# QKV projection of a hybrid transformer trunk, rewritten as seven products of halves

## The chip, the cores and the metric

The kernel runs on one core of a Trainium2 chip. The metric is the device time of one execution in microseconds. Three runs of the kernel before took 2496.66, 2497.51 and 2498.68 us; their median is 2497.51 us. A profiled execution of its own gives the trace that is read below.

The core has five engines that run their own instruction lists and meet only at semaphores: TensorE (PE, matmuls and transposes, results in PSUM), VectorE (DVE), ScalarE (ACT), GpSimd (POOL, which works on SBUF alone here) and SyncE (SP, which here issues nearly all DMAs).

## The reference, cut to what matters

Two layers (DEPTH = 2) act on h of 1024 tokens x 1024 features, float32. Each layer does:

```
hn  = rmsnorm(h)
qkv = hn @ w_qkv                    # 1024 x 1024 times 1024 x 2304
aq, ak, av, bq, bk, bv = split(qkv) # columns 0:512, 640, 768, 1280, 1792, 2304
ya = sliding_window_attention(rope(rmsnorm(aq)), rope(rmsnorm(ak)), av)   # group A
yb = chunked_attention(rmsnorm(bq), rmsnorm(bk), bv)                      # group B
h += concat(ya, yb) @ w_o
h += conv_gated_mlp(rmsnorm(h))
h += (p @ w_proj) * sigmoid(rmsnorm(h) @ w_gate)
```

The norm of q and k is over the 64 features of each head; rope turns the first 16 of them, in group A alone. The change concerns the second line and what hangs on it directly.

## The kernel before

Every large product is done in three passes: each float32 operand is split into a high part (rounded to the matmul's fp32r format) and a low part (the rest), and TensorE adds high x high, high x low and low x high (`products`, L2175). ScalarE writes high parts (a copy that rounds), VectorE or GpSimd the low parts (whole minus high).

The projection of one layer: h is transposed by TensorE, 64 blocks of 128 x 128 through PSUM, into `xT` (8 k tiles of 128 features, high and low, 1024 tokens); the attention norm's gain is multiplied in here, its 1/rms only when results leave PSUM. The 2304 columns are taken in six chunks of 384 (`QC`). A chunk's weights come in four slots, each two k tiles (128 partitions x 768 values, 384 KB). For a slot SP loads `w_raw` (two buffers), ScalarE writes the high part into `w_hl` (two buffers; `high`, L1072), GpSimd the low part (`low`, L882), and TensorE runs it against all eight token tiles, one PSUM bank each (`row`, L2183). ScalarE and GpSimd work on the full 1024 columns of the buffer. When a chunk is full, ScalarE copies each bank to `qkv` with the token's 1/rms and squares it into `sq` (two buffers); VectorE reduces the squares of each head (L1666). The last chunk holds values only, so it has no squares; under it the reciprocal roots of all heads are refined (`refine`, L1605) and head 0's q (VectorE) and k (GpSimd) are scaled. GpSimd rotates q and k of group A, two token tiles in each of the chunks 2 to 5 (`rotate`, L895). Behind the last rows TensorE transposes head 0's q and k for group B (`entry_fills`).

Group B then runs head by head, eight token tiles each (`attend`): scores on TensorE, bias and maximum on VectorE (`add_bias`), exponentials on ScalarE, transposes of the probabilities and products with the values on TensorE. Behind the first items of a head TensorE transposes the next head's k and q (`fill`), which GpSimd has scaled (`copies`). Group A and the output projection follow, then the gated MLP and the gate, whose products are already written as seven products of halves (and are not touched).

At the start of a layer (`qkv_entry`) the transposes of h, the high and low parts of `xT` and the first rows are interleaved, while ScalarE and VectorE square four token tiles each for the norm. In layer 0 all this waits for the loads of h, four of 1 MB, with the first two weight slots between them.

## Time and profile before

| | before |
|---|---|
| median of 3 runs | 2497.51 us |
| profiled execution | 2496.49 us |
| its span (first to last instruction) | 2494.7 us |
| granted TensorE clock | 0.999 of full |
| TensorE busy | 2460.4 us, 99% |
| VectorE, ScalarE, GpSimd busy | 1348.7, 1263.3, 1034.8 us |
| HBM traffic | 90 GB/s over the span |

Busy times are unions of the instructions' spans; issuing a DMA or waiting is not busy. The chain of waits goes back from the last instruction, at each step to what released it. A group of instructions has a line of the kernel, an engine, the tiles written and read, the count, the busy time and the mean duration of one. A time line has start and duration in microseconds and, in brackets, the idle time before and what ended it.

### The profile page before, as it was taken

How to read it: one execution, taken by the hardware profiler on the slowest of the kernel's cores; microseconds unless marked ns; L12 is line 12 of the kernel's file. 1: busy time of each engine (PE TensorE's matmuls, PEld its weight loads, DVE VectorE, ACT ScalarE, POOL GpSimd, SP SyncE). 2: the span in 40 equal slices, each digit the busy share in tenths (PEclk: the TensorE clock that was granted, in tenths of full speed). 3: DMA queues.
4: the chain of work that ended last, by engine and by line, in shares of the span. 5: the costliest groups of instructions: out<-in, count | busy, mean ns of one | idle time of the engine just before them, and what ended most of it. 6: DMA issues, size and time to landing. Idle time of an engine off the chain costs nothing.

```text
span 2494.7 us, 37383 instructions
## 1 busy us (share of the span) xinstructions
PE 2460.4 (99%) x12992; PEld 2150.7 (86%) x12992; DVE 1348.7 (54%) x1876; ACT 1263.3 (51%) x1966; POOL 1034.8 (41%) x783
## 2 busy tenths in 40 slices
PE   8999999999999999999999999999999999999999
PEld 8999998878888888888899999988788888888887
DVE  3114664376656668873341146733856656778732
ACT  4335773465555554344353467734655555533342
POOL 3455241158788850001224442412578878400011
PEclk9999999999999999999999999999999999999999
DMA  4112000313333358431111120003133243573312
GB/s 166 45 51 55 20 15 26 118 51 109 111 95 109 94 172 294 124 109 43 45 39 45 50 53 28 10 26 127 48 112 109 80 125 110 183 268 123 99 46 84
DMA packets 187901, 225.61 MB, mean 90 GB/s; under 512 B 16112, under 2 KB 118896, under 8 KB 187792
## 3 DMA queue, kind: packets, MB, share of 16 engines
q1 hardware_dynamic: 187200, 221.69, 28.1%
q0 software_dynamic: 592, 2.46, 0.3%
q8 instruction: 69, 1.13, 0.2%
q14 instruction: 40, 0.33, 0.0%
HBM read 169.08 MB, written 55.36 MB: 90 GB/s over the span
## 4 chain that ended last, share of the span: by engine, by line
PE 86%; DVE 5%; ACT 4%; issue 3%; POOL 1%; DMA 0%; ACTq 0%; DVEq 0%; POOLq 0%; SPq 0%
PE ps L2179 10%; PE ps L2181 10%; PE ps L2180 10%; PE ps L2637 10%; PE ps L2639 10%; PE ps L2640 10%; PE ps L2663 6%; PE ps L2661 6%; PE ps L2662 6%; PE ps L2413 3%; PE ps L2402 1%; PE ps L2374 1%; PE ps L2506 1%; PE ps L2331 1%; PE ps L2473 1%
## 5 line engine op out<-in xcount | busy, mean ns | idle before, releaser
L885 POOL TENSOR_TENSOR w_hl<-w_raw,w_hl 128x1024 fp32r<-128x1024 f32 x84 | 203.1, 2418 | 989.5 <-ACT w_hl L1076 989.5
L2179 PE MATMUL ps<-w_hl,xT 128*128 128x384 f32 (+1 forms) x1280 | 460.1, 359 | 3.1 <-POOL w_hl L885 1.0
L2181 PE MATMUL ps<-w_hl,xT 128*128 128x384 f32 (+1 forms) x1280 | 456.3, 356 | 0.0
L2180 PE MATMUL ps<-w_hl,xT 128*128 128x384 f32 (+1 forms) x1280 | 456.0, 356 | 0.0
L1076 ACT ACTIVATE w_hl<-w_raw 128x1024 fp32r<-128x1024 f32 x84 | 89.1, 1060 | 430.5 <-PE ps L2181 404.7
L2179 PEld LDWEIGHTS ps<-w_hl,xT 128*128 128x128 f32 x1280 | 240.3, 188 | 24.4 <-issue 2.5
L2181 PEld LDWEIGHTS ps<-w_hl,xT 128*128 128x128 f32 x1280 | 240.2, 188 | 20.2
L2180 PEld LDWEIGHTS ps<-w_hl,xT 128*128 128x128 f32 x1280 | 240.4, 188 | 19.1
L2009 DVE SCALAR_TENSOR_TENSOR ps<-c_up,ccols,ps 128x1023 f32<-128x1023 f32 x84 | 107.8, 1283 | 142.3 <-ACT ps L1430 142.3
L1666 DVE TENSOR_REDUCE q_sum<-sq 128x384 f32 x80 | 44.2, 553 | 251.4 <-ACT sq L1138 251.4
L1988 DVE TENSOR_TENSOR c_up<-ps,kept 128x512 f32<-128x512 f32 x126 | 86.6, 689 | 125.1 <-ACT kept L1389 69.4
L2661 PE MATMUL ps<-bd_two,ad 128*128 128x512 f32 x392 | 152.5, 389 | 0.0
L2662 PE MATMUL ps<-bd_two,ad 128*128 128x512 f32 x392 | 152.5, 389 | 0.0
L2663 PE MATMUL ps<-bd_two,ad 128*128 128x512 f32 x392 | 152.5, 389 | 0.0
L1465 ACT ACTIVATE ad<-ad_raw 128x1024 fp32r<-128x1024 f32 x84 | 82.8, 986 | 108.4 <-DMA ad_raw<-v_rows 105.9
L2637 PE MATMUL ps<-x_four,ring_three 128*128 128x512 f32 x336 | 131.3, 391 | 3.9 <-POOL ring_three L1013 3.9
L2637 PE MATMUL ps<-x_four,ring_four 128*128 128x512 f32 x336 | 131.1, 390 | 1.5 <-ACT kept L1389 1.5
L1013 POOL TENSOR_TENSOR ring_four<-t_sum,ring_four 128x512 fp32r<-128x512 f32 x82 | 115.9, 1413 | 37.8 <-ACT ring_four L1316 36.8
L2640 PE MATMUL ps<-x_four,ring_four 128*128 128x512 f32 x336 | 130.8, 389 | 0.0
L2640 PE MATMUL ps<-x_four,ring_three 128*128 128x512 f32 x336 | 130.8, 389 | 0.0
L2639 PE MATMUL ps<-x_four,ring_three 128*128 128x512 f32 x336 | 130.7, 389 | 0.0
L2639 PE MATMUL ps<-x_four,ring_four 128*128 128x512 f32 x336 | 130.7, 389 | 0.0
(292 smaller groups left out, 6087.1 us busy)
## 6 DMA issues: line engine op xcount, KB each, us to landing
ad_raw<-v_rows SPq DMA_DIRECT2D x70, 512.0 KB, 3.7
raw_a<-in_w_up SPq DMA_DIRECT2D x44, 512.0 KB, 5.0
raw_g<-in_w_up SPq DMA_DIRECT2D x44, 512.0 KB, 5.3
...
w_raw<-in_w_qkv SPq DMA_DIRECT2D x48, 384.0 KB, 3.2
...
```

The costliest lines, as they stand in the source:

```text
L885: nc.gpsimd.tensor_tensor(w_hl[:, slot % 2, 1, :], w_raw[:, slot % 2, :], w_hl[:, slot % 2, 0, :].bitcast(F), ALU.subtract) \
L1013: nc.gpsimd.tensor_tensor(at[:, 1, :].rearrange("p (k n) -> p k n", k=4), weight_of(u - 1 if p < 0 else u, abs(p)), at[:, 0, :].bitcast(F) ...
L2009: nc.vector.scalar_tensor_tensor(out=at[:, 1:], in0=src[:, :SEQ - 1], scalar=ccols[:, ds(L * (8 * FT) + m + 2 * FT, 1)], in1=at[:, 1:], op ...
L2179: nc.tensor.matmul(dst, lhs[:, k, 0, cols], wh, start=first, stop=False)
L2180: nc.tensor.matmul(dst, lhs[:, k, 0, cols], wl, start=False, stop=False)
L2181: return nc.tensor.matmul(dst, lhs[:, k, 1, cols], wh, start=False, stop=last)
L2637: nc.tensor.matmul(dst, wh, xs[:, 0, k], stop=False, skip_group_check=True, start=k == 0 and (q in (1, 2, 5) or (v, q) == (UNITS - 1, 4)))
L2639: nc.tensor.matmul(dst, wh, xs[:, 1, k], start=False, stop=False, skip_group_check=True)
L2640: mm = nc.tensor.matmul(dst, wl, xs[:, 0, k], start=False, stop=k == 3, skip_group_check=True)
L2661: nc.tensor.matmul(d_bank(n, t), xh[:, e, cols], wh[:, e], start=k == 0 and e == 0, stop=False)
L2662: nc.tensor.matmul(d_bank(n, t), xh[:, e, cols], wl[:, e], start=False, stop=False)
L2663: mm = nc.tensor.matmul(d_bank(n, t), xl[:, e, cols], wh[:, e], start=False, stop=k == STEPS_OF - 1)
```

## The change

The projection is done as Strassen's seven products. h's transpose is divided into four quarters: A11 and A12 are tokens 0 to 511 with features 0 to 511 and 512 to 1023, A21 and A22 the other tokens. The weights are divided likewise into B11 to B22, halves of 512 features by 1152 columns; the results C11 to C22 are 512 tokens by 1152 columns. A product takes one quarter or a sum or difference of two quarters of A, and the same of B. Each product is taken in three chunks of 384 columns, so there are 21 steps (m) a layer, each of two slots (42 a layer), each slot two k tiles against four token tiles. Products come in the order 3, 5, 7, 4, 1, 2, 6. A step uses four PSUM banks, the next step the other four.

Where a product takes two weight quarters, SP loads two blocks of 384 KB and GpSimd adds or subtracts them (`qkv_sum`) before the high part; low parts and sums work on 768 columns. Raw buffers are three for the first block and two for the second. The transposed h is kept whole (`x_keep`); VectorE makes the input sums and low parts of the next product, ScalarE the high parts, in a ring of three; the two sums for product 6 are made on GpSimd. A bank is written to its first target by ScalarE (`first_writes`) and added to the others by VectorE (`q_add`). Squares are taken from `qkv` once a block is final. The reciprocal roots are made in two parts, after steps 18 and 19; the last step's adds are interleaved with the start of group B. The rotations move to GpSimd's list behind the copies of heads 1 to 4 of group B, and the values' layout copies on SP behind the last bias load. The load of the bias table moves from GpSimd's DMA queue to SP's, and the fill of `w_raw` with zeros goes.

The diff, cut to its core, its indentation shortened; after the constants come SP's list, GpSimd's (three pieces and the order of the calls), ScalarE's (start of a layer, main loop, squares), VectorE's (adds, the wait of an input sum, the rest of a step, main loop, start of group B) and TensorE's (start of a layer, a row, main loop). On ScalarE the wait for the norm's factors (`s_rstd_ready`) stands between `norm_root(0)` and the main loop.

```diff
-SLOTS = QCHUNKS * 4 + 8 + 10
-ENTRY_FILLS = {5: (0, 1), 6: (2,), 7: (3,)}
-RAW_DMAS = 16 * (SLOTS // 2)
+Q_ORDER = (3, 5, 7, 4, 1, 2, 6)
+Q_WEIGHTS = {3: ("B12", "B22"), 5: ("B22",), 7: ("B21", "B22"), 4: ("B21", "B11"), 1: ("B11", "B22"),
+             2: ("B11",), 6: ("B11", "B12")}
+Q_MINUS = (3, 4)
+Q_INPUTS = {5: ("A11", "A12", 1), 7: ("A12", "A22", -1), 1: ("A11", "A22", 1), 2: ("A21", "A22", 1),
+            6: ("A21", "A11", -1)}
+Q_FIRST = {3: (("C12", 1), ("C22", 1)), 5: (("C11", -1),), 4: (("C21", 1),)}
+Q_ADDS = {5: (("C12", 1),), 7: (("C11", 1),), 4: (("C11", 1),), 1: (("C11", 1), ("C22", 1)),
+          2: (("C21", 1), ("C22", -1)), 6: (("C22", 1),)}
+Q_FINAL = {5: "C12", 1: "C11", 2: "C21", 6: "C22"}
+Q_CHUNKS = QCHUNKS // 2
+QSTEPS = 7 * Q_CHUNKS
+O0 = 2 * QSTEPS
+SLOTS = O0 + 8 + 10
...
+names, n = Q_WEIGHTS[q_product(slot // 2)], q_twos(slot)
+if len(names) == 2:
+    if L * Q_TWO + n >= 2:
+        sp.wait_ge(s_w_sum, L * Q_TWO + n - 1)
+    sp.dma_start(other_raw(slot).rearrange("p (k n) -> p k n", k=2), qkv_block(L, slot, names[1])) \
+        .then_inc(other_loaded[slot % 2], 16)
+sp.wait_ge(s_w_low_ready, L * SLOTS + (slot + 1 if slot < 2 else slot))
+sp.dma_start(one_raw(slot).rearrange("p (k n) -> p k n", k=2), qkv_block(L, slot, names[0])) \
+    .then_inc(one_loaded[slot % 3], 16)
...
+def qkv_sum(slot):
+    names = Q_WEIGHTS[q_product(slot // 2)]
+    if len(names) == 2:
+        n = q_twos(slot)
+        pool.wait_ge(one_loaded[slot % 3], L * (RAW_DMAS if slot % 3 < 2 else ONE_DMAS) + 16 * (slot // 3 + 1))
+        pool.wait_ge(other_loaded[slot % 2], L * (8 * Q_TWO) + 16 * (n // 2 + 1))
+        nc.gpsimd.tensor_tensor(one_raw(slot), one_raw(slot), other_raw(slot),
+                                ALU.subtract if q_product(slot // 2) in Q_MINUS else ALU.add) \
+            .then_inc(s_w_sum, 1)
...
-for slot in range(9):
-    low(slot)
+qkv_sum(0)
+qkv_sum(1)
+for slot in range(O0):
+    qkv_low(slot)
     if slot in between:
         between[slot]()
...
+if slot in (O0 - 10, O0 - 6):
+    input_sum(12 if slot == O0 - 10 else 13)
+if slot + 2 < O0:
+    qkv_sum(slot + 2)
...
+for hd in range(B_HEADS):
+    copies(hd)
+    if hd == 0:
+        low(O0)
+    if 1 <= hd <= TT // 2:
+        rotate(2 * hd - 2)
+        rotate(2 * hd - 1)
+    if hd == TT // 2:
+        pool.wait_ge(s_rope_step, L * 2 * TT + (2 * TT + C_ROPE))
+        nc.gpsimd.memset(v_chunks[:, :, :, HD:A_VALUES], 1.0).then_inc(s_v_set, 1)
...
+first_keep(0)
+first_keep(2)
+qkv_high(L, 1)
+first_keep(4)
+first_keep(6)
+square_tile(0)
+first_keep(8)
+qkv_high(L, 2)
+square_tile(1)
+first_keep(10)
+square_tile(2)
+first_keep(12)
+first_keep(14)
+square_tile(3)
 norm_root(0)
...
+for m in range(1, QSTEPS - 1):
+    qkv_high(L, 2 * m + 1)
+    first_writes(m - 1)
+    head_squares(m - 1)
+    if m == QSTEPS - 2:
+        act.wait_ge(s_q_mean_ready, L * 2 + 1)
+        nc.scalar.activation(q_rstd[:, :, 0:24], q_sum[:, :, 0:24], ACT.Sqrt).then_inc(s_q_rms_ready, 1)
+    qkv_high(L, 2 * m + 2)
+    if m % 3 and m < QSTEPS - 3:
+        input_high(2 * (m // 3 + 1) + m % 3 - 1)
+qkv_high(L, O0 - 1)
+head_squares(QSTEPS - 2)
...
+def head_squares(m):
+    if q_normed(m):
+        for t in range(4):
+            n = q_squares(m) + t
+            act.wait_ge(s_q_added, L * Q_SUMS + (q_adds(m) + t + 1))
+            act.wait_ge(s_head_sums, L * Q_SQUARES + (n + 1))
+            nc.scalar.activation(sq[:, n % 2, :], q_out(Q_FINAL[q_product(m)], m, t), ACT.Square) \
+                .then_inc(s_q_squared, 1)
...
+def q_add(m, target, t):
+    name, sign = Q_ADDS[q_product(m)][target]
+    if q_product(m) in Q_FIRST:
+        dve.wait_ge(s_q_copied, L * Q_COPIES + (q_copies(m) + t + 1))
+    else:
+        step_row(m, t)
+    nc.vector.scalar_tensor_tensor(out=q_out(name, m, t), in0=q_bank(m, t)[:, 0:QC],
+                                   scalar=q_rstd_of(name, sign, t), in1=q_out(name, m, t),
+                                   op0=ALU.mult, op1=ALU.add).then_inc(s_q_added, 1)
...
+one, other, sign = Q_INPUTS[Q_ORDER[i // 2]]
+if i % 2:
+    dve.wait_ge(s_w_used, L * SLOTS + (6 * (i // 2 - 1) + 4 + 1 + C_USED))
...
+def step_rest(m):
+    for t in range(4):
+        if len(Q_ADDS.get(q_product(m), ())) > 1:
+            q_add(m, 1, t)
+        if q_normed(m):
+            head_sum(m, t)
...
+for m in range(1, QSTEPS):
+    step_adds(m - 1)
+    i = 2 * (m // 3 + 1)
+    made = i < 14 and Q_ORDER[i // 2] in Q_INPUTS and Q_ORDER[i // 2] != 6
+    if m % 3 == 0 and m > 1:
+        input_low(2 * (m // 3) + 1)
+    if m % 3 == 1 and made:
+        input_sum(i)
+    if m < QSTEPS - 1:
+        step_rest(m - 1)
+    if m % 3 == 1 and i < 14:
+        input_low(i)
+    if m % 3 == 2 and made:
+        input_sum(i + 1)
+    if m == QSTEPS - 2:
+        dve.wait_ge(s_head_sums, L * Q_SQUARES + (Q_SQUARES - 4 + C_SUMS))
+        q_mean(0, slice(0, 24))
+        q_refined(0, slice(0, 24))
...
+dve.wait_ge(s_q_added, L * Q_SUMS + q_adds(QSTEPS - 3))
+dve.wait_ge(s_q_copied, L * Q_COPIES + Q_COPIES)
+for f in range(4):
     fill_low(0, f, True)
-add_bias(0)
-fill_low(0, 3, True)
-for n in range(1, LEAD_S):
+    q_add(QSTEPS - 1, 0, f)
+for n in range(LEAD_S):
     add_bias(n)
+q_refined(1, slice(24, QK_HEADS))
...
 slot_ready(0)
-rows(0, 0, 1, 2, 3)
-pe.wait_ge(x_loaded[2], 16)
-pe.wait_ge(x_loaded[3], 16)
-for m in range(TT, TT + 4):
-    transposes(m)
+pe.wait_ge(s_xlow, L * XFILLS + 2)
+for t in range(4):
+    pe.wait_ge(s_gate_added, L * 2 * TT + (C_GATE - 3 + t))
+    q_row(0, 0, t)
+    transposes(4 + t)
 slot_ready(1)
+pe.wait_ge(s_xlow, L * XFILLS + 4)
+pe.wait_ge(h_loaded[2], 16)
+pe.wait_ge(h_loaded[3], 16)
 for t in range(4):
-    rows(1, t)
-    transposes(TT + 4 + t)
-rows(0, 4, 5, 6, 7)
-rows(1, 4, 5, 6, 7)
-row_chunk(0, 0, 0, QC, lambda t: None, s_qkv_full, (2, 3))
+    q_row(0, 1, t)
+    transposes(8 + 2 * t)
+    transposes(9 + 2 * t)
...
+def q_row(m, kp, t):
+    pair = input_ring(2 * (m // Q_CHUNKS) + kp)
+    for kk in range(2):
+        mm = products(q_bank(m, t)[:, 0:QC], pair, t, kk, w_hl[:, kp], kk, QC,
+                      kp == 0 and kk == 0, kp == 1 and kk == 1)
+    if kp and t < 3:
+        mm.then_inc(s_q_full, 1)
+    if t == 3:
+        mm.then_inc(s_w_used, 1)
...
+for m in range(1, QSTEPS):
+    for kp in range(2):
+        slot_ready(2 * m + kp)
+        if m % Q_CHUNKS == 0:
+            pe.wait_ge(s_xlow, L * XFILLS + input_number(2 * (m // Q_CHUNKS) + kp))
```

## Rows read from the trace of the kernel before

**Rows 1.** Page: busy us (share) xinstructions of each engine; chain by engine.
```profile
PE 2460.4 (99%) x12992; PEld 2150.7 (86%) x12992; DVE 1348.7 (54%) x1876; ACT 1263.3 (51%) x1966; POOL 1034.8 (41%) x783
...
PE 86%; DVE 5%; ACT 4%; issue 3%; POOL 1%; DMA 0%; ACTq 0%; DVEq 0%; POOLq 0%; SPq 0%
```

**Rows 2.** Waits of TensorE: waited for, us in total, times, longest.
```profile
PE ps L2264 <- DMA h<-in_x: 8.5, 2, 6.7
```

**Rows 3.** Windows: us, busy (xcount) PE PEld DVE ACT POOL, clock, DMA share, GB/s.
```profile
60.00:90.00 30.00, 30.00 (x175) 30.00 (x174) 4.42 (x8) 12.45 (x20) 9.15 (x4) 1.00 0.14 40
```

**Rows 4.** Instructions of GpSimd lines: count, ns min/median/max, first and last start, forms.
```profile
L885 POOL TENSOR_TENSOR w_hl<-w_raw,w_hl x84: 2347/2394/3385, 9.1 to 2468.9; 128x1024 fp32r<-128x1024 f32 x84
...
L1013 POOL TENSOR_TENSOR ring_four<-raw_a,ring_four x40: 1277/1296/2302, 535.5 to 2128.1; 128x512 fp32r<-128x512 f32 x40
```

**Rows 5.** Groups by line and form: count, busy us, mean ns, idle before.
```profile
L1076 ACT ACTIVATE w_hl<-w_raw 128x1024 fp32r<-128x1024 f32 x84 | 89.1, 1060 | 430.5 <-PE ps L2181 404.7 <-PE ps L2663 18.9 <-DMA w_raw<-in_w_qkv 4.4
...
L2066 DVE TENSOR_TENSOR ad<-ad_raw,ad 128x1024 fp32r<-128x1024 f32 x70 | 85.3, 1219 | 22.6 <-ACT ad L1465 22.6
...
L1649 DVE SCALAR_TENSOR_TENSOR xT<-ps,ncols,xT 128x512 fp32r<-128x512 f32 x64 | 44.8, 746 | 54.6 <-ACT xT L1102 54.4
L1666 DVE TENSOR_REDUCE q_sum<-sq 128x384 f32 x80 | 44.2, 553 | 251.4 <-ACT sq L1138 251.4
```

**Rows 6.** Time line of ScalarE, last chunk's copies: start, us, instruction, count.
```profile
213.11 2.20 ACT L1164 ACTIVATE qkv<-ps,h_rstd 128x384 f32<-128x384 f32 x4
```

**Rows 7.** Time lines of GpSimd and VectorE near 1240 us.
```profile
1239.72 2.41 POOL L885 TENSOR_TENSOR w_hl<-w_raw,w_hl 128x1024 fp32r<-128x1024 f32 x1 [8.48 <-ACT w_hl L1076]
...
1240.61 2.07 DVE L2157 TENSOR_TENSOR gate_s<-gate_s,pp 128x512 f32<-128x512 f32 x1 [40.22 <-ACT gate_s L1586]
...
1243.32 0.69 DVE L2157 TENSOR_TENSOR gate_s<-gate_s,pp 128x512 f32<-128x512 f32 x1
```

**Rows 8.** Chain in the first 60 us; time line of TensorE at 14.5 us.
```profile
3.11 7.33 DMA h<-in_x
...
21.76 0.44 PE ps L2264 x4
...
14.53 0.42 PE L2179 MATMUL ps<-w_hl,xT 128*128 128x384 f32 x1
```

**Rows 9.** DMA issues on the page; then the first 30 us: GB/s, issues.
```profile
w_raw<-in_w_qkv SPq DMA_DIRECT2D x48, 384.0 KB, 3.2
...
GB/s 0 0 84 112 110 371 426 416 384 402 355 426 396 377 396 415 426 388 415 426 410 354 309 330 373 293 0 0 0 22 0 0 0 0 0 0 0 0 0 0
...
w_raw<-in_w_qkv SPq DMA_DIRECT2D x4, 384.0 KB, 6.4
```

**Rows 10.** Time lines of ScalarE and VectorE, layer 1, norm before the projection.
```profile
1273.83 1.06 ACT L1085 ACTIVATE junk<-h 128x1024 f32<-128x1024 f32 x1
...
1275.94 1.28 ACT L1067 ACT_TABLE_LOAD   x1
...
1279.06 0.17 DVE L1626 COPY h_rstd<-h_rms 128x8 f32<-128x8 f32 x1
```

**Rows 11.** Time lines of VectorE, TensorE and ScalarE, from projection to group B.
```profile
188.31 1.65 DVE L1610 RECIPROCAL q_rstd<-q_rstd 128x240 f32<-128x240 f32 x1 [0.47 <-ACT q_rstd L1150]
...
220.38 0.70 PE L2374 MATMUL ps<-ks,qs 128*128 128x128 f32 x4
...
221.34 0.39 ACT L1202 ACTIVATE probs<-scores,neg_max 128x128 f32<-128x128 f32 x1
...
224.05 1.04 PE L2331 MATMUL ps<-ident,k_nat 128*128 128x128 f32 x8
...
239.75 1.04 PE L2331 MATMUL ps<-ident,k_nat 128*128 128x128 f32 x8
```

**Rows 12.** Time line of GpSimd: one rotation, first and last instruction.
```profile
197.49 1.72 POOL L902 TENSOR_TENSOR qkv<-qkv,gains_a 128x512 f32 x2
...
201.27 0.35 POOL L917 TENSOR_TENSOR qkv<-rope 128x80 f32 x1
```

More of the change, by code:

```diff
@@ L58 @@
 A_QDONE, LOWS = 2 + A_UNITS - 1, B_FILLS + 4
-O0 = QCHUNKS * 4
 P0 = O0 + 8
@@ L637, in trunk @@
         s_stored = sem("stored")
-        x_loaded = [sem(f"x_loaded{j}") for j in range(TT // 2)]
         h_loaded = [sem(f"h_loaded{j}") for j in range(TT // 2)]
@@ L689, in tiled @@
                     return src.rearrange("a (k p) n -> p (a k) n", p=P)
-                for j in range(0 if L else 2, 4):
-                    load(j, 0, 0, rows2(j, QC), tiled(w_qkv[ds(L, 1), 256 * j:256 * j + 256, 0:QC]))
-                with sp.Fori(1, QCHUNKS) as i:
-                    for j in range(4):
-                        load(j, 4, i, rows2(j, QC),
-                             tiled(w_qkv[ds(L, 1), 256 * j:256 * j + 256, ds(i * QC, QC)]))
+                for slot in range(0 if L else 2, O0):
+                    load_qkv(L, slot)
                 def load_o(j):
@@ L1092, in norm_root, with x_high @@
                     nc.scalar.activation(h_rms[:, tiles], h_mean[:, tiles], ACT.Sqrt).then_inc(s_rms_ready, 1)
-                def x_high(first, gain, between={}, order=ENTRY, bank=entry_bank):
-                    for n, (k, half) in enumerate(order):
+                def x_high(first, gain, between={}):
+                    for n, (k, half) in enumerate(ENTRY):
                         act.wait_ge(s_xfill, L * XFILLS + (first + n + 1))
@@ L1100, in x_high @@
                         rows = slice(half * HALF, (half + 1) * HALF)
-                        dst, src = (xT[:, k, 0, rows], bank(n)) if gain is not None else (entry_rows(n, 0), entry_copied(n))
+                        dst, src = (xT[:, k, 0, rows], entry_bank(n)) if gain is not None else (entry_rows(n, 0), entry_copied(n))
                         nc.scalar.activation(dst, src, ACT.Copy, scale=scale).then_inc(s_xhigh, 1)
@@ L1637, in norm_squares, with x_low @@
                     dve.wait_ge(s_squares_v, L * TT + (base + TT // 2))
-                def x_low(first, gain, order=ENTRY, bank=entry_bank):
-                    for n, (k, half) in enumerate(order):
+                def x_low(first, gain):
+                    for n, (k, half) in enumerate(ENTRY):
                         dve.wait_ge(s_xhigh, L * XFILLS + (first + n + 1))
@@ L2267, in transposes @@
                             last.then_inc(s_xfill, 1)
-                    def rows(j, *tiles):
-                        for t in tiles:
-                            if t < 4:
-                                pe.wait_ge(s_xlow, L * XFILLS + max(t + 1, 2 * j + 2))
-                            else:
-                                pe.wait_ge(s_xlow, L * XFILLS + (TT + t + 1))
-                            if j == 0:
-                                copied_row(0, t)
-                            row(0, QC, j, t, s_qkv_full)
@@ new lines, in entry_fill @@
+                def entry_fill(f):
+                    x, half, b = fills(0)[f]
+                    pe.wait_ge(s_q_added, L * Q_SUMS + (q_adds(QSTEPS - 2) + f + 1))
+                    if half == 0:
+                        if x == "q":
+                            pe.wait_ge(s_q0_ready, L + 1)
+                        else:
+                            pe.wait_ge(s_kn_ready, L * 10 + 1)
+                    src = q_nat[:, b] if x == "q" else k_nat[:, b]
+                    for t in range(4):
+                        done = nc.tensor.transpose(fill_bank(0, f, True)[:, t * P:(t + 1) * P],
+                                                   src[:, 4 * half + t].rearrange("p a d -> p (a d)"), ident[:, :])
+                    done.then_inc(s_fill_ready, 1)
```

466 lines of the change are left out of this document (315 added, 151 removed).

## The prediction

> **What bounds the kernel now.** Read first the page's busy times and its chain by engine [rows 1]: TensorE is busy 99% of the span and makes 86% of the chain; the others are idle about half the time. Then TensorE's waits [rows 2]: its whole idle time is 2494.7 - 2460.4 = 34 us, and the largest piece, 8.5 us, is the first load. So time falls only if TensorE issues less, and each microsecond in which it newly waits is added in full. Then a window inside the projection [rows 3]: TensorE is busy for all of 30 us with 175 matmuls of 384 columns, so one costs 30 / 175 = 0.1714 us, at a granted clock of 1.00 (the 2.4 GHz level). VectorE, ScalarE and GpSimd work 4.4, 12.5 and 9.2 us of the 30. Before, a slot of weights (two k tiles) feeds eight token tiles: 8 x 6 x 0.1714 = 8.2 us. After, it feeds four: 4.1 us. The question is who can follow.
>
> **What is removed.** A layer's projection has 8 token tiles x 8 k x 6 chunks x 3 = 1152 matmuls; after, 7 products x 3 chunks x 4 tiles x 4 k x 3 = 1008 of the same width. 2 x 144 x 0.1714 = 49.4 us less on TensorE; the 64 transposes a layer stay. The loops fix this count.
>
> **The loop of a slot.** A step is one product of one chunk: two slots, 8.23 us. Steps are m = 0 to 20, slots 2m and 2m+1; "T" is the time since TensorE ended step m-1. For each slot TensorE releases a buffer, ScalarE makes the high part, GpSimd the low part. The shape 128x768 has no row: for GpSimd it lies between 1.30 (128x512) and 2.39 (128x1024), I take 1.85, the middle [rows 4]; for ScalarE between the 0.55 of a 384 copy and 1.06, I take 0.85 [rows 5, 6]. With hand-overs: 0.2 + 0.85 + 0.1 + 1.85 + 0.1 = 3.1 us of the 4.1, so a high part may come 1.0 us late at no cost; beyond that TensorE stands. Five of seven products also need a sum on GpSimd: low + sum = 3.7 of 4.1 us. It fits, with 0.4 to spare.
>
> **ScalarE held up in mid-stage (each layer).** Its program puts the copies and squares of step m-1 between the two high parts of step m. Copies cost 0.55, VectorE's adds 0.58 (between a 384 reduce, 0.55, and a 512 add, 0.75), its sums of two 128x1024 tensors 1.22 [rows 5, 6]. The buffer of squares has two places, so square 3 waits for the second reduce.
> - m = 4 (product 5): first high ends T 0.95, four copies T 3.1, adds T 3.9, then VectorE makes an input sum (5.1) before it reduces; square 3 ends T 6.75, the second high part 7.6, low 9.5, due at 8.23: 1.3 us.
> - m = 5: its input sum first waits for the release of the step's own first slot (T 4.1), and the reduces stand behind it: 1.7 us.
> - m = 14 (product 1): the same wait, then second adds and reduces in turn: input sum T 5.5, add and reduce 6.7, again 7.8, square 3 at 8.3, high 9.2, low 11.1, due 8.23: 2.9 us.
> - m = 12 and 6: an input's low part stands behind four adds that wait for four copies; it ends near T 5.1, wanted at 4.1: 1.2 and, with TensorE already late, 0.5 us.
> These 7.6 us count in full, since TensorE has nothing else then. They are 3 if the two engines overlap better than my serial sum, 9 if worse. TensorE's own new wait, for a bank's adds of two steps back, is met by then.
>
> **VectorE against GpSimd.** A low part runs from 1239.72 to 1242.13; a VectorE product of two SBUF tensors, begun at 1240.61, takes 2.07 us in place of 0.69 and ends 0.55 after GpSimd [rows 7]; the slowest low part took 3.39 [rows 4]. The new input sums and input low parts have both operands in SBUF: nine of them (1.22 each, 11 us) fall in slots 12 to 29, where GpSimd has 18 x 0.4 = 7 us to spare. I add 1.4 a layer; bounds 0 (they fall into its gaps) and 5 (most do not). Mid-stage: 7.6 + 1.4 = 9 a layer, 18 in all, bounds 6 and 28.
> The Trainium skill, page "SBUF — State Buffer", section "Who interferes with whom", makes it a lock: a VectorE instruction with two SBUF inputs and a GpSimd instruction that reads SBUF contend, and the second waits out the whole first. The pair above agrees, with its 0.55 us after GpSimd's end. If the two shared the port instead, this 1.4 would go.
>
> **Start of layer 0.** Before, the second h load landed at 3.11 + 7.33 = 10.44 and the first product ran at 14.53 [rows 8]. The queue moves some 400 GB/s there [rows 9]. Now each of the first two slots loads two blocks of 384 KB between the h loads, 768 KB more, so slot 1's last block lands near 13.4 in place of 11.4; and GpSimd sums slots 0 and 1 before the low part of slot 0: 15.3, then 17.1. First product +2.6. By then four banks are transposed, before eight: 4 x 0.44 = +1.8 [rows 8]. Slot 1's low part stands behind slot 2's sum, whose loads follow the constants: +2.5 (0 to 3).
> Then the norm. Step 0 with its twelve transposes is 8 x 1.03 + 12 x 0.44 = 13.5 us, and the fourth slot is wanted at 13.5 + 4.1 = 17.6 after the first product. Its high part now stands behind ScalarE's wait for the norm's factors; before, two were made ahead of that wait. ScalarE's last square ends about 14.8 (twelve high parts and keeps of 0.65, two weight parts, four squares of 1.2). In layer 1, square to factors took 1279.23 - 1273.83 = 5.4 us [rows 10]; less the square itself (1.2) and a weight part no longer there (1.0), plus a negation (0.2): factors at 18.2, high and low 21.1: 3.5 us, and 0.9 as eight copies then precede the next high part. Layer 0 has no table load (1.3) there: 2.2 + 0.9.
> Layer 0: 2.6 + 1.8 + 2.5 + 3.1 = 10.0 (4 to 14). Layer 1: 4.4 (0 to 7); its first two sums (3.7 us) lie under the gate's last rows, without which they would be added. The fill of w_raw goes, and the bias table's load moves from GpSimd's queue to the end of SP's constants; nobody waits for it before group B.
>
> **Into group B.** Before, a last chunk of 33 us, values only, hid the QK factors; now they end in steps 19 and 20. VectorE, in order after step 19: the rest of the refine (its reciprocal took 1.65 us for 240) [rows 11], to 1.4; four adds 2.3; head 0's q 1.2; four reduces 2.2; small work 2.3; four fill low parts, each with a last add, 5.3: done at 14.7, when TensorE ended at 8.2 + 4 x 0.4 = 9.8. Before, the first exponential ran 221.34 - 220.38 = 1.0 us after TensorE went on to the scores, now about 5.5; head 1's fill came 3.7 after (224.05), and now waits for a second refine and GpSimd's copy, about 10. From 4.5 and 6.3 I take 5.5 a layer, 11 in all (4 to 16: 2 if the small work overlaps, 8 with two lock waits).
> The rotations cost 201.62 - 197.49 = 4.1 us each on GpSimd [rows 12]; two fall in each of four heads of 239.75 - 224.05 = 15.7 us [rows 11], which leaves 7.5 for a head's copies: hidden; if not, each head waits for the excess. On SP the value loads move behind the last bias load, still a head and more ahead of their use: nothing.
>
> **Sum.** -49.4 + 10.0 + 4.4 + 18 + 11 = -6.0. The profiled execution took 2496.5 (span 2494.7), so 2490.5; the median is 1.0 above that execution: 2491.5. With all lower bounds, 4 + 0 + 6 + 4 = 14: -35, 2462; with all upper, 14 + 7 + 28 + 16 = 65: +16, 2513.
>
> **Rivals.** (a) Most of the gain stays: the new work finds gaps, 15 to 30 us are lost, 2463 to 2478, say 2471. For it: all helpers are half idle [rows 1]; against it: the waits above come from the order of instructions, not from load. (b) Slower: the ring of raw weights is the bound. A block is asked for when the low part three slots back is done; three slots then take landing + 7.6 us of GpSimd work, against 12.3 on TensorE: it decides from a landing of 4.7 us. Landings were 3.2, but 6.4 with full queues [rows 9], and loads rise from 24 to 72 a layer. At 6.4 a slot is 0.55 late; over 30 slots with sums and two layers +33, 2525; at 5.2, +10, 2501.5. Against it: a DMA share of 0.14 [rows 3]. (c) Starts and ramps at their upper bounds: 37 for 25.4, 2503.
>
> **Chances.** Forecast 0.50, its own range 2482 to 2502; (a) 0.22; (b) 0.18; (c) 0.10. No change is within 0.2%, 5 us, about what a measurement here can tell. Faster: 0.25 of the forecast and all of (a), 0.47. Slower: (b), 0.06 of (c), 0.05 of the forecast: 0.29. The rest, 0.24, is the same. Range 2466 to 2516, a tenth beyond either end.
>
> **What would show it.** Matmuls down by 288; TensorE's idle time up from 34 us to about 78; its waits naming GpSimd's low part of w_hl at slots 3, 10, 12 and 30 of each layer, 1 to 4 us each; the first product at about 17; the first exponential 4 to 6 us after the last fill. Gaps at every slot with a sum would mean (b); idle time under 60 us, (a); a head of group B much over 15.7 us, that the rotations are not hidden.

## The result, and the profile after

The kernel after takes 2504.78 us (median of 10 runs, 2502.08 to 2506.71) against 2497.57 us (10 runs, 2496.43 to 2498.68) on the same chip: a ratio of 1.0028, 95% interval 1.0018 to 1.0038. It is slower by 0.28% where the forecast was 0.24% faster. The profiled execution took 2506.71 us, the slowest of the ten; its mean granted clock is 0.992 (0.999 before).

The page: span, busy times, TensorE and its clock in 40 slices, the chain by engine. To compare with [rows 1].

```profile
span 2504.9 us, 36613 instructions
...
PE 2433.6 (97%) x12704; PEld 2116.9 (85%) x12704; DVE 1521.4 (61%) x2114; ACT 1293.0 (52%) x2020; POOL 1212.2 (48%) x881
...
PE   7998999999999999999989999999999999999999
...
PEclk9999999999999999999989999999999999999999
...
PE 77%; DVE 7%; issue 6%; POOL 4%; ACT 4%; DMA 1%; SPq 0%; ACTq 0%; POOLq 0%; DVEq 0%
```

The 288 matmuls are gone, as planned: 12704 for 12992. But TensorE's busy time fell by 2460.4 - 2433.6 = 26.8 us only, not by 49.4, and its idle time rose from 34.3 to 2504.9 - 2433.6 = 71.3 us. Whom it waits for (us in total, times, longest; to compare with [rows 2]):

```profile
PE ps L2554 <- POOL w_hl L1051: 16.2, 10, 3.8
PE ps L2634 <- DMA h<-in_x: 9.4, 2, 6.8
PE ps L2554 <- DVE xv L1998: 6.6, 6, 2.1
PE ps L2768 <- DVE qs L2091: 5.6, 3, 2.2
PE ps L2725 <- POOL k_nat L1034: 5.3, 2, 2.8
...
PE ps L2554 <- issue: 3.7, 1, 3.7
...
PE ps L2554 <- DVE x_keep L1918: 1.5, 1, 1.5
```

Next the windows of both layers' projections; the column to read is the clock, behind POOL's busy time. In [rows 3] it was 1.00.

```profile
15.00:60.00 45.00, 38.32 (x210) 37.05 (x211) 22.70 (x30) 25.96 (x47) 25.62 (x17) 0.96 0.61 194
...
140.00:150.00 10.00, 8.79 (x42) 8.82 (x43) 5.70 (x9) 1.70 (x4) 6.22 (x3) 0.83 0.37 111
220.00:260.00 40.00, 33.85 (x250) 32.11 (x251) 24.65 (x65) 27.30 (x62) 29.29 (x41) 0.87 0.10 31
1250.00:1290.00 40.00, 33.18 (x179) 31.04 (x178) 28.01 (x45) 25.21 (x42) 14.72 (x8) 0.86 0.21 59
1290.00:1320.00 30.00, 29.25 (x163) 28.93 (x162) 11.98 (x13) 19.47 (x35) 12.67 (x8) 0.96 0.36 106
1320.00:1460.00 140.00, 134.04 (x765) 131.53 (x764) 99.39 (x155) 60.26 (x97) 117.27 (x59) 1.00 0.53 152
1460.00:1500.00 40.00, 34.29 (x249) 32.30 (x248) 25.91 (x64) 27.95 (x62) 27.25 (x40) 0.87 0.09 27
```

What is missing to 1.00, times the length of the window, is time lost: 1.8 + 1.7 + 5.2 + 5.6 + 1.2 + 5.2 = 20.7 us, in six places (two of them lie between 1250 and 1320 us). The last view names them. It is TensorE's time line: two of its first products, two products 5 us later, and its long waits (in brackets).

```profile
17.58 0.52 PE L2555 MATMUL ps<-w_hl,xv 128*128 128x384 f32 x1
17.90 0.52 PE L2556 MATMUL ps<-w_hl,xv 128*128 128x384 f32 x1
...
22.81 0.34 PE L2555 MATMUL ps<-w_hl,xv 128*128 128x384 f32 x1
22.99 0.34 PE L2556 MATMUL ps<-w_hl,xv 128*128 128x384 f32 x1
...
42.81 0.61 PE L2554 MATMUL ps<-w_hl,xv 128*128 128x384 f32 x1 [2.95 <-POOL w_hl L1051]
...
141.21 0.41 PE L2554 MATMUL ps<-w_hl,xv 128*128 128x384 f32 x1 [2.13 <-DVE xv L1998]
...
229.50 1.76 PE L2725 MATMUL ps<-ident,k_nat 128*128 128x128 f32 x7 [2.43 <-POOL k_nat L1034]
...
1262.34 0.66 PE L2554 MATMUL ps<-w_hl,xv 128*128 128x384 f32 x1 [3.74 <-issue]
...
1286.28 0.69 PE L2554 MATMUL ps<-w_hl,xv 128*128 128x384 f32 x1 [3.07 <-POOL w_hl L1051]
...
1385.80 0.41 PE L2554 MATMUL ps<-w_hl,xv 128*128 128x384 f32 x1 [2.10 <-DVE xv L1998]
```

Where the clock has fallen behind a stall, matmuls of 384 columns start 0.32 us apart (the 1.2 GHz level; from 43.22 to 46 us, for one), else 0.17 to 0.18. The first products, too, ran 0.32 apart until 22.4 us, which the clock column doesn't show: (22.4 - 17.1) / 2 = 2.7 us more. The balance closes: -49.4 (matmuls) + 37.0 (new idle time, 71.3 - 34.3) + 23.4 (half clock) = +11.0; the spans differ by 10.2. The busy times alone give 49.4 - 26.8 = 22.6 us for the half clock.

### The profile page after: what moved, and what is told of

It reads as the page before. It is cut to its first block, busy times and chain, and to the rows that moved or that the text cites. A ratio compares the mean times of both kernels' runs of the same rounds, so it can differ in the third digit from the quotient of the medians.

```text
span 2504.9 us, 36613 instructions
## 1 busy us (share of the span) xinstructions
PE 2433.6 (97%) x12704; PEld 2116.9 (85%) x12704; DVE 1521.4 (61%) x2114; ACT 1293.0 (52%) x2020; POOL 1212.2 (48%) x881
## 4 chain that ended last, share of the span: by engine, by line
PE 77%; DVE 7%; issue 6%; POOL 4%; ACT 4%; DMA 1%; SPq 0%; ACTq 0%; POOLq 0%; DVEq 0%
PE ps L3031 9%; PE ps L3034 9%; PE ps L3033 9%; PE ps L2554 7%; PE ps L2556 7%; PE ps L2555 7%; PE ps L3055 6%; PE ps L3056 6%; PE ps L3057 5%; PE ps L2807 3%; POOL w_hl L1051 2%; PE ps L2796 2%; PE ps L2725 1%; PE ps L2768 1%; PE ps L2900 1%
## 5 line engine op out<-in xcount | busy, mean ns | idle before, releaser
L1026 POOL TENSOR_TENSOR w_hl<-w_raw,w_hl 128x1024 fp32r<-128x1024 f32 x36 | 86.1, 2393 | 763.3 <-ACT w_hl L1247 763.3
L2554 PE MATMUL ps<-w_hl,xv 128*128 128x384 f32 x672 | 233.2, 347 | 28.7 <-POOL w_hl L1051 16.2
L2555 PE MATMUL ps<-w_hl,xv 128*128 128x384 f32 x672 | 228.8, 341 | 0.0
L2556 PE MATMUL ps<-w_hl,xv 128*128 128x384 f32 x672 | 228.6, 340 | 0.0
L2554 PE MATMUL ps<-w_hl,xT 128*128 128x512 f32 x512 | 202.0, 394 | 1.4 <-DVE xT L1900 0.7
L2556 PE MATMUL ps<-w_hl,xT 128*128 128x512 f32 x512 | 199.6, 390 | 0.0
L2555 PE MATMUL ps<-w_hl,xT 128*128 128x512 f32 x512 | 199.3, 389 | 0.0
L2554 PEld LDWEIGHTS ps<-w_hl,xv 128*128 128x128 f32 x672 | 129.3, 192 | 36.1 <-POOL w_hl L1051 22.0
L1051 POOL TENSOR_TENSOR w_hl<-w_raw,w_hl 128x768 fp32r<-128x768 f32 x56 | 112.4, 2007 | 77.5 <-ACT w_hl L1269 76.9
L1970 DVE SCALAR_TENSOR_TENSOR qkv<-ps,h_rstd,qkv 128x384 f32<-128x384 f32 x168 | 96.1, 609 | 75.9 <-ACT qkv L1357 51.1
L1247 ACT ACTIVATE w_hl<-w_raw 128x1024 fp32r<-128x1024 f32 x36 | 38.1, 1058 | 191.3 <-PE ps L2556 169.9
L3031 PE MATMUL ps<-x_four,ring_three 128*128 128x512 f32 x336 | 131.4, 391 | 3.8 <-POOL ring_three L1185 3.8
L3031 PE MATMUL ps<-x_four,ring_four 128*128 128x512 f32 x336 | 131.1, 390 | 1.5 <-ACT kept L1638 1.5
L3033 PE MATMUL ps<-x_four,ring_four 128*128 128x512 f32 x336 | 130.8, 389 | 0.0
L3034 PE MATMUL ps<-x_four,ring_three 128*128 128x512 f32 x336 | 130.8, 389 | 0.0
```

The source lines that it names most:

```text
L1051: nc.gpsimd.tensor_tensor(w_hl[:, slot % 2, 1, 0:2 * QC], one_raw(slot), w_hl[:, slot % 2, 0, 0:2 * QC].bitcast(F), ALU.subtract) \
L2554: nc.tensor.matmul(dst, lhs[:, k, 0, cols], wh, start=first, stop=False)
L2555: nc.tensor.matmul(dst, lhs[:, k, 0, cols], wl, start=False, stop=False)
L2556: return nc.tensor.matmul(dst, lhs[:, k, 1, cols], wh, start=False, stop=last)
L3031: nc.tensor.matmul(dst, wh, xs[:, 0, k], stop=False, skip_group_check=True, start=k == 0 and (q in (1, 2, 5) or (v, q) == (UNITS - 1, 4)))
L3033: nc.tensor.matmul(dst, wh, xs[:, 1, k], start=False, stop=False, skip_group_check=True)
```

## Experiments

All ratios are to runs of the kernel before on the same chip, with 95% intervals; 1.0028 is the kernel after. Code is cut to its core, with `...` for what is left out; times "less than after" are against 2504.78 us.

**1. Stalls put into the kernel before (run stalls).** GpSimd repeats parts of a low part (its own waits and counts are left out below):

```diff
+held = ({4: (1024, 1024, 390), 6: (1024, 1024, 810), 8: (1024, 1024, 1024, 200)},
+        {4: (1024, 1024, 600), 6: (1024, 1024, 1024), 8: (1024, 1024, 1024, 640)})[L]
 for slot in range(9):
+    for n in held.get(slot, ()):
...
+        nc.gpsimd.tensor_tensor(w_hl[:, slot % 2, 1, 0:n], w_raw[:, slot % 2, 0:n],
+                                w_hl[:, slot % 2, 0, 0:n].bitcast(F), ALU.subtract)
...
     low(slot)
```

> The kernel before, nothing of the change in it. GpSimd forms the low part of six weight slots of the projection two to four times over, so that TensorE waits for it: aimed at stalls of 1.0, 2.0 and 3.0 us at slots 4, 6 and 8 of layer 0 and 1.5, 2.5 and 4.0 us at the same slots of layer 1, 14 us in all (a slot's low part ends about 4.7 us ahead of its use, and each repeat takes 2.39 us, a part of the columns in proportion). Theory (a stall of some 2 us or more is followed by a stretch at half clock): behind the longer ones the granted clock falls to 0.50 for 3.4 to 6.8 us each, as in the kernel after, and the time rises by the stalls and by half of those stretches: 14 + 6 to 12, 2517 to 2524 us. Rival (the clock fell because of what the new projection executes, its mix of engines or the shorter products, not because TensorE stood still): granted clock 1.00 throughout, 14 us more, 2511 to 2512 us.

2522.4 us, 1.0093 (1.0078 to 1.0109), inside the range of the theory. The six stalls came out at 1.5 to 4.4 us, 16 us in all. First TensorE's time line, then windows around the stalls (clock third from the end):

```profile
55.02 0.44 PE L2190 MATMUL ps<-w_hl,xT 128*128 128x384 f32 x1 [1.51 <-POOL w_hl L886]
...
74.16 0.44 PE L2190 MATMUL ps<-w_hl,xT 128*128 128x384 f32 x1 [2.20 <-POOL w_hl L886]
...
94.55 0.68 PE L2190 MATMUL ps<-w_hl,xT 128*128 128x384 f32 x1 [3.45 <-POOL w_hl L886]
...
1304.47 0.43 PE L2190 MATMUL ps<-w_hl,xT 128*128 128x384 f32 x1 [1.94 <-POOL w_hl L886]
...
1325.64 0.44 PE L2190 MATMUL ps<-w_hl,xT 128*128 128x384 f32 x1 [2.66 <-POOL w_hl L886]
...
1348.51 0.68 PE L2190 MATMUL ps<-w_hl,xT 128*128 128x384 f32 x1 [4.38 <-POOL w_hl L886]
```

```profile
50.00:60.00 10.00, 8.49 (x49) 8.18 (x48) 3.18 (x6) 5.64 (x11) 7.86 (x5) 1.00 0.38 122
70.00:80.00 10.00, 7.80 (x45) 7.48 (x44) 0.00 (x0) 1.06 (x1) 6.37 (x3) 1.00 0.28 79
92.00:100.00 8.00, 5.45 (x23) 5.46 (x24) 0.55 (x1) 1.29 (x2) 4.67 (x2) 0.79 0.35 98
...
1304.00:1312.00 8.00, 7.53 (x34) 7.54 (x35) 0.39 (x1) 0.64 (x1) 2.71 (x2) 0.79 0.36 98
1325.00:1333.00 8.00, 7.36 (x33) 7.34 (x34) 0.00 (x0) 0.00 (x0) 2.92 (x2) 0.79 0.36 98
1345.00:1357.00 12.00, 8.49 (x35) 8.50 (x36) 0.58 (x2) 1.32 (x2) 5.62 (x3) 0.72 0.24 66
1640.00:1650.00 10.00, 9.11 (x57) 8.90 (x56) 6.27 (x16) 4.47 (x7) 0.54 (x1) 0.69 0.16 52
```

Nothing of the change is in this kernel, and the clock falls all the same: in or just behind the stalls of 1.94, 2.66, 3.45 and 4.38 us, not behind those of 1.51 and 2.20. Idle time rose by 16 us (2523.7 - 2473.4 = 50.3), busy time by 2473.4 - 2460.4 = 13.0 for the same matmuls; what is missing to 1.00 in the five low windows is 11.5 of it. A microsecond of stall cost (16 + 13) / 16 = 1.8 us in this execution, 24.5 / 16 = 1.5 by the medians. The 1.8 is high, because the window from 1640 us (3.1 of the 11.5) lies far from any of the six stalls. The rival, that the clock belongs to what the new projection executes, falls. (The Trainium skill, page "TensorE: Matmul & The Clock Gate", section "HAM oscillation — how this bites in real kernels", prices the time spent at the lower clock at half of it. The trace agrees: the five windows, reckoned so, give 11.5 of the 13.0 us.)

**2. The waits left, TensorE kept busy in three of them (run busy).** Needless transposes go in 32 times at layer 1's start, 20 times ahead of head 1's fill, and 16 times here:

```diff
 if t == 1 and first and hd == 0:
+    for x in range(16):
+        nc.tensor.transpose(ps[:, 1, x % 4 * P:(x % 4 + 1) * P], h[:, x % 4, 0:P], ident[:, :])
     pe.wait_ge(s_fill_low, L * LOWS + i * fc + (fbase + 4))
```

> The kernel after, with 32 needless 128x128 transposes on TensorE in the wait ahead of the first product of layer 1, and 16 + 20 in two of the waits of each layer's ramp into group B; nothing waits for what they write and no wait is taken away. Theory (an idle TensorE makes the clock fall, and the fall costs half of the stretch): the 6.8 us at half clock behind the start of layer 1 go (3.4 us less), and those of the two ramps (10.2 us each) shrink or go (2 to 5 us less each): 7 to 13 us less, 2492 to 2498 us, although nothing useful was added. Rival (the fall has another cause, or costs nothing on the path): the same stretches at half clock, and 0 to 2 us more from transposes that run past the end of the wait: 2504 to 2507 us.

2499.84 us, 1.0005 (0.9996 to 1.0014): 5 us less than after, with work added and no wait removed; the theory had 7 to 13 us less, its rival nothing. Windows of the ramp of layer 0, the start of layer 1, its ramp:

```profile
220.00:260.00 40.00, 37.55 (x309) 35.25 (x307) 25.15 (x68) 29.66 (x69) 29.42 (x41) 1.00 0.08 23
1250.00:1290.00 40.00, 36.73 (x231) 35.19 (x230) 26.95 (x43) 27.68 (x48) 16.26 (x8) 0.96 0.19 57
1450.00:1490.00 40.00, 37.55 (x293) 35.31 (x292) 28.97 (x74) 27.27 (x60) 28.65 (x40) 1.00 0.12 37
```

0.87, 0.86 and 0.87 became 1.00, 0.96 and 1.00. In these three places an idle TensorE is the cause of the fall, and the fall is on the path. Elsewhere this execution lost where after had not: the wait of 2.10 us at 1379.24, the same as after's at 1385.80, was followed by 0.66 from 1380 to 1385 us.

**3. Stalls taken away one by one.** Run slot3 rounds slot 3's weights before the norm's root; lows turns two calls; copies moves one wait; start brings layer 1's first input parts forward.

```diff
 square_tile(3)
+qkv_high(L, 3)                                # slot3, on ScalarE
...
 norm_root(0)
...
+if m % 3 == 0 and m > 1:                      # lows, on VectorE
+    input_low(2 * (m // 3) + 1)
 step_adds(m - 1)
-if m % 3 == 0 and m > 1:
-    input_low(2 * (m // 3) + 1)
...
-if hd == 1:                                   # copies, on GpSimd
+if hd == 4:
     pool.wait_ge(s_q_rstd_ready, L * 2 + 2)
...
+if n and L < DEPTH - 1 and t == ROW - 1:      # start, VectorE's gate loop (ScalarE's alike, t == ROW)
+    first_low(0, L + 1)
+    first_low(1, L + 1)
```

> ScalarE rounds the weights of slot 3 before the norm's square root instead of after the wait for the finished norm. Theory (a stall costs its own length and, where the granted clock falls behind it, half of the stretch at half clock): the stalls of 2.95 and 3.07 us ahead of slot 3 go in both layers, and with them the half-clock stretches behind them (3.4 us in layer 0, 6.8 us in layer 1, worth 1.7 and 3.4 us): 6.0 + 5.1 = 11 us less, about 2494 us. Rival 1 (the clock falls for another reason than the stall): the stretches at half clock stay, 6 us less, about 2499 us. Rival 2 (the wait moves on to the weights or banks of the next slots): 0 to 3 us less, 2502 to 2505 us.

> VectorE forms the low part of a product's second input half before the sums of the step before it, not after. Theory: the waits for the low part at the second slot of a new product go (0.38, 2.13, 0.76 us in layer 0; 0.40, 2.10, 0.78 us in layer 1: 6.5 us), and with the 2.13 us stall of layer 0 the 3.4 us at half clock behind it (1.7 us): about 8 us less, 2496.5 us. Rival 1 (clock falls for another reason): 6.5 us less, 2498 us. Rival 2 (the sums, now later, hold the banks of the step after next): waits for the sums appear at the first slots of the steps, 0 to 3 us less.

> GpSimd waits for the second part of the head factors at head 4, the first that uses it, instead of at head 1. Theory: the waits for k_nat at the ramp (2.43 and 2.85 us) shrink to about 0.2 us each: 5 us less, 2500 us; the clock still falls at the ramp, as the 3.8 us of idle time of TensorE ahead of it stay, so the half-clock stretch stays between 6.8 and 10.2 us and 0 to 1.7 us per layer come on top: 2496 to 2500 us. Rival (the ramp is bound by VectorE's queue of low parts, bank sums and scores, and the copies were only the last of equals): less than 2 us less, over 2503 us.

> In layer 1 ScalarE and VectorE form the high and low parts of the first two input tiles ahead of the last one (ScalarE) and the last two (VectorE) gate sums of layer 0. Theory: the first product of layer 1 waits about 1.3 instead of 3.7 us, and the clock does not fall behind so short a wait: 2.4 + 1.7 to 3.4 us less, 2499 to 2501 us. Rival (the later gate sums hold the banks of the first product's later rows, or the next norm ends later by as much): the wait moves into slots 0 to 4, 0 to 2 us less.

| run | us | ratio | interval |
|---|---|---|---|
| slot3 | 2508.69 | 1.0043 | 1.0029 to 1.0057 |
| lows | 2501.74 | 1.0013 | 1.0004 to 1.0022 |
| copies | 2500.17 | 1.0008 | 0.9999 to 1.0017 |
| start | 2502.82 | 1.0016 | 1.0007 to 1.0025 |

copies did as expected (4.6 us less than after). lows gave 3 of 8: every wait for an input's low part went, but waits of 1.2 us for weights came at slot 38 of both layers. start cut the first wait from 3.74 to 1.70 and gave 2 of 4 to 6. slot3 cost 3.9 us: the wait went from slot 3 to slot 4, as its second rival said, but it also grew, by more than that rival's range (2502 to 2505 us) allows. TensorE's waits at slot 4, then ScalarE in layer 0:

```profile
49.00 0.44 PE L2556 MATMUL ps<-w_hl,xv 128*128 128x384 f32 x1 [3.80 <-POOL w_hl L1051]
...
1290.77 0.69 PE L2556 MATMUL ps<-w_hl,xv 128*128 128x384 f32 x1 [4.93 <-POOL w_hl L1051]
```

```profile
42.44 3.88 ACT L1358 ACTIVATE qkv<-ps,h_rstd 128x384 f32<-128x384 f32 x8 [1.50 <-DVE h_rstd L1879]
46.16 0.89 ACT L1269 ACTIVATE w_hl<-w_raw 128x768 fp32r<-128x768 f32 x1
```

Slot 4's rounding stands behind the norm and eight first writes.

**4. The norm (runs slot34, norm, combo).** slot34 is slot3 with `qkv_high(L, 4)` behind `norm_root(0)`. norm adds squares in the waits for transposes and first writes bank by bank (`for t` outside, targets inside). combo is slot34 + lows + copies, with ScalarE's second rounding ahead of the head squares and the weight sums from slot 38 on one slot later.

> ScalarE rounds the weights of slot 3 before the norm's square root and those of slot 4 between it and the wait for the finished norm, ahead of the eight first writes. Theory (run slot3 only moved the stall: slot 4's rounding stood behind the norm and 3.86 us of first writes): with both ahead of the wait neither slot stalls, and the half-clock stretches behind them go: 6.0 + 5.1 us less than after, about 2494 us. Rival (the norm's end itself is the bound: the first writes, now 0.8 us later, hold the banks that slot 4 needs): a wait for the banks of 1 to 4 us per layer appears at slot 4, and the time stays between 2498 and 2505 us.

> As run slot34, and the norm of the layer's input earlier: ScalarE and VectorE take the squares of the token tiles in the waits for the transposes, ahead of the kept copies, and ScalarE makes the eight first writes bank by bank (both blocks of one bank, then the next). Theory (slot 34's run showed the wait where it comes from: the step after next wants its banks back 16.5 us after the first product, and the first writes that empty them wait for the norm): the norm ends about 2.6 us earlier and the first bank is free 1.5 us sooner after it, so that of the waits at slot 4 (3.8 and 2.6 us) nothing or under 0.5 us stays, and the half-clock stretches behind them go: 2502 - 6.4 - 3.4 = 2492 us. Rival (the wait moves on once more, to the weights of slots 5 and 6): idle time of TensorE as in slot34, 2499 to 2503 us.

> Slot 3 and 4 roundings early (as run slot34), low parts ahead of the sums (as lows), the wait for the second head factors at head 4 (as copies), and two more: ScalarE rounds a step's second slot ahead of the head squares, and GpSimd forms the last input sum ahead of the weight sums of slots 38 and on, which move one slot later. Theory (the waits add up, each with its half-clock stretch): 11 us for slots 3 and 4, 3.0 and 4.6 us as lows and copies measured, and about 3 us per layer of waits for low parts of weights (0.75, 0.74, 1.62, 1.2): 2505 - 24.6 = 2480 us, between 2477 and 2488, faster than before by 0.4 to 0.8%. Rival (GpSimd, with 3.7 us of work per slot of 4.1 us in the steps of two weights, is the bound of the whole projection): the stalls come back elsewhere as waits for low parts, idle time of TensorE stays over 55 us, and the time is between 2492 and 2500 us.

2502.0 (1.0017, 1.0007 to 1.0026), 2502.46 (1.0019, 1.0010 to 1.0028), 2500.7 us (1.0006, 0.9997 to 1.0015). In slot34 and combo TensorE waits 3.8 us (layer 0) and 2.6 us (layer 1) for the first writes at slot 4; in norm only 1.04 and 0.38 us there, but 2.2 at slot 5. Each gain came back one slot later, as the rivals of slot34 and norm had it. combo missed its theory by 20 us: its profiled execution has 2501.4 - 2430.4 = 71.0 us of idle time, as much as after (71.3), with new waits for the weights' low parts (in layer 0, 2.00 us at 89.14 and 1.78 at 168.42).

**5. Everything, and what was still in the way (runs full, fullramp, full2, full2d).** full is combo + norm + start, with `input_sum(i + 1)` ahead of `step_rest(m - 1)`; fullramp also makes the first head's four low parts ahead of the last step's sums.

> All the waits taken together: early norm and roundings (as norm), low parts ahead of the sums (as lows) with the second half's input sum ahead of the head sums, the second head factors at head 4 (as copies), roundings ahead of the head squares and the weight sums of slots 38 and on one slot later (as combo), and the earlier start of layer 1 (as start). Theory (idle time of TensorE, with the half-clock stretches that follow it, is all that stands between the change and its saving of 49.4 us): idle falls from 71 to about 45 us and the half-clock stretches outside the ramps go: 2505 - 26 - 10 = 2469 us, between 2464 and 2480, faster than before by 0.7 to 1.3%. Rival (GpSimd's low parts and sums are a bound of their own: 3.7 us of each 4.1 us slot): the waits come back as waits for low parts, 2485 to 2497 us.

> As full, and VectorE's queue at the ramp in another order: the four low parts of the first head, the first scores, then the four sums of the last step (before: a low part and a sum in turn), its constants ahead of the last head sums. Theory: the second scores wait 1.8 us less, the first 0.6 us, and half of it is given back at the transposes, which wait for the sums: about 1 us per layer less than full, 2 to 5 us with a half-clock stretch of the ramp that goes. Rival: the sums late by as much as the low parts are early: the same as full within 1 us.

full: 2493.18 us, 0.9979 (0.9970 to 0.9988), faster than before but 24 us short of its theory and inside its rival's range: idle time fell from 71.3 to 2490.9 - 2425.9 = 65.0 us, not to 45. fullramp: 2497.3 us, 0.9989 (0.9980 to 0.9998), 4 us more than full, where its theory had less and its rival the same: the transposes then wait 1.6 us for the sums. Why the norm, begun earlier, ends no earlier shows in full's time lines, VectorE, then GpSimd:

```profile
38.11 4.32 DVE L1874 TENSOR_TENSOR h_tmp<-h_tmp,h_mean 128x8 f32<-128x8 f32 x1
...
38.74 1.87 POOL L1044 TENSOR_TENSOR w_raw_c<-w_raw_c,qkv 128x768 f32<-128x768 f32 x1
...
40.55 1.86 POOL L1051 TENSOR_TENSOR w_hl<-w_raw,w_hl 128x768 fp32r<-128x768 f32 x1
```

A product of eight columns takes 4.32 us: it ends at 42.43, just behind GpSimd's weight sum and low part (42.41). Alone it takes 0.17 (full2, below). That is the contention of [rows 7] at its worst. In after the norm's short instructions (38.78 to 39.84 us) fell into a gap of GpSimd (34.62 to 40.92), and bringing both forward made them meet: in norm, too, one of them takes 4.32 us, in slot34 3.84 and in combo 3.82, so it had a part in what section 4 found. full2 lets GpSimd wait:

```diff
+if slot == 3:                                 # GpSimd, ahead of slot 5's sum
+    pool.wait_ge(s_rstd_ready, L * NORMS + 1)
```

> As full, and three changes of order: GpSimd starts slot 5's weight sum only when the norm is done (in full, VectorE's 128x8 products of the norm waited 1.6 and 4.3 us for GpSimd instructions to end in layer 0, 1.9 and 1.7 in layer 1), it makes slot 1's low part ahead of slot 2's sum, and in layer 1 VectorE's squares go one kept copy later. Theory (VectorE's SBUF instructions wait out GpSimd's): the norm ends 3 to 4 us earlier in layer 0 and 2 in layer 1, the waits at slots 4 and 5 (1.05 + 2.18 and 0.2 + 2.21 us) and the half-clock stretches behind them (3.4 us each) go, the wait at slot 1 (1.5 us) and those for kept copies in layer 1 (3.4 us) shrink: 2493 - 10 - 3 = 2480 us, between 2477 and 2486. Rival (the first writes or the inputs' second half hold slots 4 and 5 whatever the norm does): under 4 us less than full, over 2489 us.

> As full2, with 16 needless transposes on TensorE in the wait for the second scores at each ramp into group B. Theory (a wait costs less where TensorE is kept busy in it): the half-clock stretches of the ramps (6.8 us each in full) shrink or go, 1.7 to 3.4 us each: 3 to 7 us less than full2. Rival (the first scores' wait of 1.8 us and that of the fills, 1.9 us, are enough for the fall, or what is late there is VectorE, not TensorE): the same as full2 within 1.5 us.

full2: 2482.55 us, 0.9939 (0.9925 to 0.9953), inside its theory's range, 22 us less than after and 0.6% faster than before. The same product, and the sum that now waits for the norm:

```profile
36.39 0.17 DVE L1878 TENSOR_TENSOR h_tmp<-h_tmp,h_mean 128x8 f32<-128x8 f32 x1
...
37.34 2.87 POOL L1044 TENSOR_TENSOR w_raw_c<-w_raw_c,qkv 128x768 f32<-128x768 f32 x1 [0.34 <-DVE h_rstd L1892]
```

The waits at slots 4 and 5 are 0.31 us or less in layer 0 and 0.85 in layer 1. Three things were changed at once, so the share of each is not shown; that the norm was held by GpSimd is.

full2d is full2 with the 16 transposes of run busy. It took 2487.1 us, 0.9960 (0.9947 to 0.9974): 4.5 us slower than full2, against its theory and its rival. TensorE at the ramp:

```profile
209.95 0.55 PE L2790 MATMUL ps<-ks,qs 128*128 128x128 f32 x2 [1.81 <-DVE qs L2107]
210.30 3.51 PE L2779 MATMUL ps<-ident,h 128*128 128x128 f32 x16
```

The clock had fallen behind the wait before (1.81 us; granted 0.56 from 209.9 to 213.8 us), so they took 3.51 us, 0.22 each, and ran over a wait of 2.18: the next scores start 3.61 us behind the first ones, in full2 2.62. That is about 1 us in each layer; where the rest of the 4.5 us lies is not shown. The profiled execution was the slowest of the five (2491.28 us) and lost some 3 us more at half clock in group A, near 374 us.

**6. Without the weight sums (run nosum).**

```diff
-nc.gpsimd.tensor_tensor(one_raw(slot), one_raw(slot), other_raw(slot),
+nc.gpsimd.tensor_tensor(one_raw(slot)[:, 0:8], one_raw(slot)[:, 0:8], other_raw(slot)[:, 0:8],
...
```

> The kernel after with GpSimd's sums of two weight blocks cut to 8 of their 768 columns, so that five of the seven products use wrong weights; loads, waits and counts stay. Theory 1 (the order of the queues makes the waits; the sums count only where TensorE waits for one, at the start, 1.8 us, and in the steps of two weights with 0.7 to 1.6 us each): idle time of TensorE falls by 5 to 9 us and one half-clock stretch goes: 2494 to 2500 us. Theory 2 (the sums, by their own time and by holding VectorE's SBUF instructions, are most of the idle time): idle falls by 20 to 30 us, 2470 to 2482 us.

2488.11 us, 0.9965 (0.9951 to 0.9978). The kernel leaves out 760 of the 768 columns of every sum. Idle time is 2485.9 - 2424.0 = 61.9 us, 9.4 less than after (theory 1: 5 to 9), and TensorE's busy time fell by 9.6 us with the same matmuls, where theory 1 had one half-clock stretch go. So the sums cost 16.7 us by the medians, about half of it by the clock, and neither theory had the size. Most of the new waiting, 61.9 - 34.3 = 27.6 of 37.0 us, stays without them. That it comes from the order of the queues is argued, not shown; for it speaks that full2, which changes only orders and waits, gains more with all sums in place.

## Why the prediction was wrong

**The step that failed** is in its first paragraph: "each microsecond in which it newly waits is added in full". In the profiled execution each is added 1.6 times: 37.0 us of new idle time came with 23 us lost at half clock ((37.0 + 23.4) / 37.0). The sum has no term for that. It took the clock as 1.00, read from a window [rows 3] in which TensorE never stood still. Runs stalls and busy show the cause from both sides: stalls alone, put into the kernel before, make the clock fall, and needless work put into the waits of after keeps it up. Had the clock stayed, -49.4 + 37.0 would give a span of 2482 and an execution near 2484, faster than the forecast.

**The other terms** came out near their size. The start of layer 0: first product at 17.09 (17.1 forecast), slot 3's wait 2.95 (3.1); slot 1's 0.1 (2.5; up to 1.5 in the kernels built on after); a wait of 1.52 for a kept copy at slot 2 was not foreseen. Layer 1: slot 3 waits 3.07 (4.4 forecast with what follows), but the very first product waits 3.74, before 0.7: I put only the weight sums under the gate's last rows, and forgot that the first input parts stand behind the gate's sums on VectorE. Mid-stage 6.4 us in either layer (9): the waits at slots 10 (0.75; 1.3 forecast), 13 (0.38; 0.5) and 25 (2.13; 1.2) are the ones worked out; those at slots 12 and 30 do not exist, because I read the second half's input sum as ahead of the reduces, and it stands behind them; those at 31, 32 and 37 (0.76, 0.74, 1.63) I had not seen. So that total came near by luck: two of its five waits are missing, three others took their place, and no run singles out the 1.4 us for VectorE against GpSimd. The ramp of layer 0 waits 1.30 + 2.18 + 0.35 + 2.43 = 6.3 us (5.5), the first exponential 4.8 us after the last fill (4 to 6). A head of group B still takes 255.10 - 239.39 = 15.71 us: the rotations are hidden. Idle time is 71.3 us, forecast 78, so with these terms alone the sum would have come out a little too slow, not too fast.

**The rivals.** (b) is out: its sign, gaps at every slot with a sum, is missing, and loads of weights land in 3.3 to 3.8 us in the median, under its 4.7. The page's rows for the two kinds with the most loads (KB each, median us to landing):

```profile
w_raw<-in_w_qkv SPq DMA_DIRECT2D x56, 384.0 KB, 3.3
w_raw_b<-in_w_qkv SPq DMA_DIRECT2D x48, 384.0 KB, 3.6
```

(c) is near the time that came, but starts and ramps are not at their upper bounds, so that is chance. (a) did not come: no kernel here reached its 2463 to 2478 us. full2 is the nearest at 2482.55, its idle time of 56.4 us still above before's 34.3.
